# Order of work at the norms and at the ends of two attention stages in a streaming encoder layer

## What was changed

- In the norm of half 0, steps 7 and 8 move from the middle of the fourth product to its end, so the engines take up the product itself first. VectorE adds the last square of half 1 after steps 7 and 8 (`last square`).
- ScalarE and GpSimd no longer split the two next weight tiles around the last two products of the stage: ScalarE does its part after the norm's steps, and GpSimd after the middle strands of the next pair, behind INV of the second norm half.
- GpSimd otherwise does splits ahead of the strands at a product's end.
- At an attention's end, the last values (and for group 1 the last four turns and the sample values) are laid into the middle and behind the first mixing product.
- The attention of group 0 takes its tiles in the order 1, 0, 3, 2.

```diff
 def att_tiles(g):
-    return [(t, col, rows, SKEYS if rows == DEC else 128 * (4 * g.index + t + 1))
-            for t, (col, rows) in enumerate(g.tiles)]
+    order = (0, 1, 2, 3, 4) if g.sample else (1, 0, 3, 2)
+    return [(t, *g.tiles[t], SKEYS if g.tiles[t][1] == DEC else 128 * (4 * g.index + t + 1)) for t in order]
...
+def late_split(pr):
+    return any(strand[0] == "norm" and strand[2] == 0 and strand[3] >= 6 for strand in pr.end)
...
 def norm_strands(made, following, norm, alpha):
...
         at(2, "end", 6)
-        at(3, "mid", 7, 8)
-        at(3, "end", 9, 10)
+        if h == 0:
+            at(3, "end", 7, 8)
+            four[3].end.append(("last square", four[3].p))
+            at(3, "end", 9, 10)
+        else:
+            at(3, "mid", 7, 8)
+            at(3, "end", 9, 10)
...
         pair_up(memq)
+        if g.sample:
+            mixout[0].mid.append(("last turn",))
+        mixout[0].end.append(("last outputs",))
         norm_strands(mixout, memq, norm, False)
...
                         if c == 0:
+                            pe.wait_ge(nm_ready, ATT_AT[lead.g.index] + len(att_jobs(lead.g)))
                             pe.wait_ge(conv_lo_back, 16 * lead.g.index + 16)
...
+                elif kind == "last turn":
+                    turn(len(jobs) - 4)
+                    turn(len(jobs) - 3)
+                elif kind == "last outputs":
+                    if current[0].sample:
+                        values(7)
+                        turn(len(jobs) - 2)
+                        turn(len(jobs) - 1)
+                        sample_values()
+                    else:
+                        values(len(jobs) // 4 - 1)
...
                             values(n // 2 - 1)
+                        if g.sample and n == len(jobs) // 2 - 2:
+                            break
                         if n:
                             turn(2 * n)
                             turn(2 * n + 1)
-                    if g.sample:
-                        sample_values()
-                    else:
-                        values(len(jobs) // 4 - 1)
...
-                            if pr.last and not (pr is products[-1] and PLAN.segments[s + 1:] and
+                            if pr.last and not late_split(pr) and not (pr is products[-1] and PLAN.segments[s + 1:] and
                                                 PLAN.segments[s + 1][0] == "load"):
                                 split_hi(pr.tile + RING, pr)
                         for pr in prs:
                             for strand in pr.end:
                                 take_up(strand)
+                            if late_split(pr):
+                                split_hi(pr.tile + RING, pr)
...
-                if pr.j == KD - 1:
+                if pr.j == KD - 1 and h == 0:
                     add_square(pr, pr.j)
...
+                elif kind == "last square":
+                    add_square(PLAN.products[what[0]], KD - 1)
...
-                        for t, (col, rows) in enumerate(g.tiles):
-                            pool.wait_ge(s_done, 8 * t + 8)
+                        for k, (t, col, rows, _) in enumerate(att_tiles(g)):
+                            pool.wait_ge(s_done, 8 * k + 8)
...
-                        normed_first = any(strand[0] == "norm" for pr in prs for strand in pr.end)
-                        for ends in (True, False) if normed_first else (False, True):
-                            for pr in prs:
-                                if not ends and pr.last:
-                                    split_lo(pr.tile + RING)
-                                for strand in pr.end if ends else ():
-                                    take_up(strand)
+                        if any(strand[0] == "norm" and strand[2:] == (1, 0) for pr in prs for strand in pr.mid):
+                            split_lo(prs[0].tile + 2)
+                            split_lo(prs[0].tile + 3)
+                        for pr in prs:
+                            if pr.last and not late_split(pr):
+                                split_lo(pr.tile + RING)
+                        for pr in prs:
+                            for strand in pr.end:
+                                take_up(strand)
```

## What the kernel has to compute

```python
def _layer(x, ...):
    x = LN1(ALPHA * x + 0.5 * swiglu_1(x))
    proj = x @ w_mix_in                       # h, B, C, q, k, v, index queries and keys
    y_conv = B * causal_conv3(C * h)
    y_attn = dsa_attention(q, k, v, ...)      # 8 heads over the top-k keys that an index score picks
    mix = concatenate([y_conv, y_attn]) @ w_mix_out
    x = LN2(ALPHA * x + mix)
    x = LN3(ALPHA * x + mem_attention(x, mem) @ w_mem_o)
    x = LN4(ALPHA * x + 0.5 * swiglu_2(x))
```

## Baseline

| | us |
|---|---|
| median of 3 runs | 2529.94 |
| lowest and highest | 2528.02, 2529.94 |
| profiled execution, own time | 2529.03 |
| profiled execution, span | 2527.1 |
| TensorE (PE) matmul busy | 2437.4 (96%) |
| GpSimd (POOL) busy | 1376.1 (54%) |
| ScalarE (ACT) busy | 982.0 (39%) |
| VectorE (DVE) busy | 920.0 (36%) |

### Profiler output for the unedited kernel

The page is one execution under the profiler, slowest core; times in us unless marked ns, Lnnn a source line. Parts: engine busy times, 40 slices in busy tenths (PEclk is TensorE's granted clock), DMA queues, the critical chain, the costliest instruction groups (busy, mean ns, idle before and its releaser), DMA issues.

```text
span 2527.1 us, 39958 instructions
## 1 busy us (share of the span) xinstructions
PE 2437.4 (96%) x16311; PEld 2216.2 (88%) x16311; DVE 920.0 (36%) x1775; ACT 982.0 (39%) x1736; POOL 1376.1 (54%) x860
## 2 busy tenths in 40 slices
PE   8999999999999999998999999999889999999998
PEld 8888889888999999987789877888659899999998
DVE  1000002266800004277442699996364333000003
ACT  4333333543333233445543533323463435333231
POOL 4777665534666665422252676766404346666663
PEclk9999999999999999999999999999999999999999
DMA  4444532453233232533121233333402122433322
GB/s 146 123 118 117 160 92 79 136 155 103 84 93 92 84 87 78 143 103 131 38 76 34 77 99 101 118 91 94 166 1 85 50 68 82 120 109 101 92 84 69
DMA packets 425661, 245.00 MB, mean 97 GB/s; under 512 B 23008, under 2 KB 415328, under 8 KB 424720
## 3 DMA queue, kind: packets, MB, share of 16 engines
q1 hardware_dynamic: 389712, 197.88, 27.5%
q10 hardware_dynamic: 33200, 32.56, 4.0%
q0 software_dynamic: 2576, 12.07, 1.3%
HBM read 218.79 MB, written 21.74 MB: 95 GB/s over the span
## 4 chain that ended last, share of the span: by engine, by line
PE 83%; ACT 5%; DVE 4%; POOL 3%; DMA 2%; issue 2%; ACTq 0%; DVEq 0%; POOLq 0%
PE LIN L762 76%; POOL WL L2077 2%; PE TR L1091 1%; PE LIN L839 1%; ACT WH L1143 1%; PE TR L815 1%; POOL XL L2117 1%; ACT PR L1592 1%; ACT PT L1617 1%; PE LIN L1039 1%; PE TR L916 1%; DVE SC L1698 1%; DVE PR L2016 1%; DVE CB L1942 1%; PE TR L1078 1%
## 5 line engine op out<-in xcount | busy, mean ns | idle before, releaser
L2077 POOL TENSOR_TENSOR WL<-WRAW,WH 128x1024 fp32r<-128x1024 f32 (+1 forms) x378 | 889.5, 2356 | 474.4 <-ACT WH L1143 468.3
L762 PE MATMUL LIN<-XH,WH 128*128 128x256 f32 (+3 forms) x3032 | 837.6, 317 | 20.8 <-DVE Y L1766 6.4
L762 PE MATMUL LIN<-XH,WL 128*128 128x256 f32 (+3 forms) x3032 | 830.2, 314 | 0.0
L762 PE MATMUL LIN<-XL,WH 128*128 128x256 f32 (+3 forms) x3032 | 828.9, 314 | 0.0
L762 PEld LDWEIGHTS LIN<-XH,WH 128*128 128x128 f32 (+1 forms) x3032 | 528.3, 188 | 61.2 <-issue 20.4
L762 PEld LDWEIGHTS LIN<-XL,WH 128*128 128x128 f32 (+1 forms) x3032 | 528.2, 188 | 34.0
L762 PEld LDWEIGHTS LIN<-XH,WL 128*128 128x128 f32 (+1 forms) x3032 | 526.1, 188 | 33.8
L762 PE MATMUL LIN<-HH,WH 128*128 128x256 f32 (+2 forms) x1632 | 464.3, 307 | 1.7 <-POOL HL L2158 1.7
L762 PE MATMUL LIN<-HL,WH 128*128 128x256 f32 (+2 forms) x1632 | 462.1, 305 | 0.0
L762 PE MATMUL LIN<-HH,WL 128*128 128x256 f32 (+2 forms) x1632 | 461.4, 305 | 0.0
L1147 ACT ACTIVATE FG<-LIN 128x512 f32<-128x512 f32 (+3 forms) x270 | 154.9, 575 | 738.3 <-PE LIN L762 730.4
(11 more groups left out here) (200 smaller groups left out, 2049.4 us busy)
## 6 DMA issues: line engine op xcount, KB each, us to landing
WRAW<-in_ffn_gate SPq DMA_DIRECT2D x88, 512.0 KB, 3.7
WRAW<-in_ffn_up SPq DMA_DIRECT2D x88, 512.0 KB, 3.7
WRAW<-in_ffn_down SPq DMA_DIRECT2D x64, 512.0 KB, 3.8
WRAW<-in_w_mix_in SPq DMA_DIRECT2D x44, 512.0 KB, 3.8
WRAW<-in_ffn_down SPq DMA_DIRECT2D x32, 384.0 KB, 3.3
WRAW<-in_w_mix_out SPq DMA_DIRECT2D x16, 512.0 KB, 3.9
WRAW<-in_w_mem_q SPq DMA_DIRECT2D x16, 512.0 KB, 3.9
WRAW<-in_w_mem_o SPq DMA_DIRECT2D x16, 512.0 KB, 3.9
```

The lines of the kernel that those rows point to most:

```text
L762: last = pe.matmul(LIN[0:pr.rows, pr.slot, out:out + w], wt[:, pr.tile % RING, c, 0:pr.rows], x[:, c, col:col + w], start=(c == 0 and wt i ...
L2077: pool.tensor_tensor(WL[:, n % RING, 0:nk, 0:width], WRAW[:, n % 2, 0:nk, 0:width], WH[:, n % RING, 0:nk, 0:width].bitcast(F32), ALU.subtr ...
```

## Forecast, written ahead of the run

TensorE, busy 96% of the span, was taken to bound the kernel, so only its idle time could be won. 16 us in six norms plus 2 us at the second attention gave 18 us: 2512 us, range 2503 to 2522.

## On the chip

Change in run time: +0.68%.

| | kernel before | changed kernel |
|---|---|---|
| median, us | 2529.49 | 2546.62 |
| lowest to highest, us | 2528.02 to 2529.94 | 2545.88 to 2550.01 |
| profiled execution, span, us | 2527.1 | 2544.6 |

The change made the kernel slower: ratio 1.0068, 95% interval 1.0056 to 1.0080, about 17 us. The forecast was 2512 us with a range of 2503 to 2522.

A forecast was written before the change was run, and what follows sets the result against it.

The forecast's parts named there:

- The step that failed: At the norms: INV near 1288, DIAG in time, 1.2 to 1.8 us back as split wait; 2.7 us gained a norm.
- The other way to end slower: Delayed splits delay GpSimd's low parts; each norm's second pair waits 3 us or more; near 2535 us; slower 0.03.
- waits of 3.7 us a norm: TensorE's waits at each norm, for DIAG and for VectorE to read the last product, together 3.7 us.
- The wait ahead of the pair: Before the next stage's first pair, TensorE's wait for VectorE to read the last product should go: about 1.7 us.
- The split wait itself: At the next stage's third product, TensorE waits for the first postponed weight split: about 1.2 to 1.8 us.
- The attentions: Attention ends: second wins net 2 us, some 3 us hidden less about 0.8 us; first 0, within 2 us.
- the wait for the mean shift: Second attention's end: the second mixing product's mean shift waits about 0.8 us for the first output chunk, read later.
- the tile order 1, 0, 3, 2: First attention: larger first jobs and a shorter last one; the attention's net taken as 0, within 2 us.

## Afterwards

### Why the prediction was wrong

Some names first. In the second half of each norm GpSimd computes INV, VectorE makes the factors DIAG of it, and TensorE spreads DIAG between the first pair of products of the next stage and the third one. A split is GpSimd's subtraction that gives the low part WL of a weight tile, about 2.4 us long. XL is the low part of the normed input, FG a feed-forward product as ScalarE passes it on.

The forecast was a gain of 18 us from six norms (16 us) and the second attention's end (2 us). The kernel became 17 us slower, and the cause lies in the norms: in the two weight splits that GpSimd now does behind INV. With the order of all splits as before and all else changed, the kernel took 2526.78 us instead of 2546.62. With everything as changed, and only these two splits done behind DIAG and ahead of GpSimd's feed-forward work, it took 2528.38 us.

**The step that failed: with the splits behind INV, DIAG comes in time, and only a new wait of 1.2 to 1.8 us for the splits comes back.** INV did come as early against TensorE as forecast. Two things were left out.

- *VectorE and GpSimd hold each other up.* In norms 0, 1, 2 and 4 of the six, DIAG now starts at the moment when GpSimd starts a split (1295.74 and 1295.68 us in norm 2), and two DIAG take 4.66 us instead of 0.48. With GpSimd made to wait for DIAG, they took 0.48 us again, and the kernel took 2537.79 us. The wait that the change was to remove was so put back by the very splits that were moved out of its way. By the Trainium skill, page "SBUF — State Buffer", section "Who interferes with whom", VectorE's `tensor_scalar` can take a mode that needs the port pair shared with GpSimd, and then whichever of the two is first keeps the pair for its whole instruction. The trace agrees: DIAG's longest is 2383 ns, beside a split of 2.4 us, and its median 282 ns. The kernel before could have told of this: its row for DIAG has a maximum of 1457 ns (beside a split) and a median of 280 ns, and a low part XL of VectorE took 1.98 us beside a split, where the shortest took 0.43.
- *What stands between INV and the splits in GpSimd's order.* In norms 3 and 5 the next stage is the feed-forward, and GpSimd first takes up its pair's hidden product. It waits 3.83 us there for ScalarE's FG, so the split that I had put 2.4 us behind INV was done 8 us behind it, and TensorE waited 7.4 and 6.9 us. With the splits ahead of the hidden product as well (and behind DIAG), the kernel took 2528.38 us, and the longest wait for WL was 1.8 us. I had worked the sum out on one norm, whose next stage gives GpSimd nothing to do there, and multiplied by six. The other way to end slower that I had named, late low parts XL of the second half, was not the way it happened.

**The sum.** The forecast's own terms do not give its total: waits of 3.7 us a norm, less a new wait of 1.2 to 1.8 us, leave 1.9 to 2.5 us, or 12 to 15 us in six norms, where it took 2.7 and 16.

**The clock.** The forecast had no term for it. In the changed kernel's trace TensorE's granted clock fell to 1.2 GHz in each of the six norms, in that of the kernel before in one. From the start of the 7.43 us wait of norm 3 its mean over 14 us was 0.63, where the kernel before had 1.00; the products behind the wait lost 2.7 us by it, and about as much in norm 5. In norms 0, 1, 2 and 4 a short stretch at 1.2 GHz cost 1.3 to 1.8 us each against the kernel before. So of the 22 us lost in the norms some 12 us are the clock and the rest is idle time. That the short stretches come from the new idle time is not shown: with the split order of before put back, the trace has them in norms 0, 1 and 3 too (0.88 over 452 to 466 us, where the kernel before had 1.00), though TensorE waited no longer there than in the kernel before.

**The wait ahead of the pair.** TensorE starts the next stage's first pair when VectorE has read the last product. Moving steps 7 and 8 of the norm behind that reading was to win 1.7 us a norm. It won 0.65 us: the wait for VectorE fell from 9.8 to 5.9 us over six norms. VectorE still has earlier steps of the norm, and an XL held up beside a split, in front of that product. The direction was right, the term over twice too large.

**The split wait itself was nearly of the forecast's size.** With GpSimd made to wait for DIAG before the splits, and with nothing else in between, the new wait for WL was 1.93 us in norm 2, near the 1.2 to 1.8 us of the forecast.

**The attentions came to the forecast's sum, in part by luck.** The forecast was 2 us for the second (3 us hidden, less a wait of 0.8 us of the second mixing product for its mean shift) and 0 within 2 us for the first. With the attention ends alone changed, the second won 2.8 us: the waits at its end fell from 3.9 to 1.0 us, and the wait for the mean shift did not show. The first lost 0.8 us, and so the two misses cancelled. In the median of that kernel, 2528.96 against 2529.67 us of the kernel before measured beside it, no gain can be told. Whether the tile order 1, 0, 3, 2 does anything was not tried by itself; the first attention lost 0.8 to 1.3 us in the four kernels with it and 0.8 us in the one without it, so no gain of it can be seen. The clock differed there as well (0.83 over 1185 to 1215 us in the changed kernel, 0.77 in the one with the attention ends alone).

### What to carry to other kernels

When work is moved on one engine, write down that engine's whole order at the new place, once for each stage in which the pattern recurs, and what each piece there waits for; a sum made on one instance does not hold for the others. Add the terms up again before they are multiplied. When the moved work is long and on GpSimd, look which VectorE instruction will run at the same time: rows whose maximum is far above their median already tell, in the trace of before, which pairs hold each other up. And when a difference between two traces is read stage by stage, compare the granted clock of the stage first: 3.4 of the 6.2 us that one stage seemed to win were the clock.

### What the runs showed of the hardware

- Two successive VectorE instructions (DIAG) of 0.28 us each were held up by two successive GpSimd subtractions (weight splits), one by each: 4.66 us for two DIAG beside 4.65 us for two splits. VectorE did not get both done between the two splits.
- An idle time of 2.5 us in the same place was followed by a half-rate stretch (at 1.2 GHz) in one execution and not in another. Around norm 3, the kernel with the attention ends alone and the kernel before have the same order and the same 2.5 us wait for DIAG; the granted clock over 1427 to 1437 us was 0.83 in the first and 1.00 in the second:

```profile
1427.00:1437.00 10.00, 7.49 (x51) 7.28 (x51) 7.04 (x18) 6.97 (x16) 5.77 (x7) 0.83 0.19 52
```

```profile
1427.00:1437.00 10.00, 7.47 (x64) 7.26 (x63) 7.36 (x20) 7.97 (x19) 6.91 (x9) 1.00 0.23 67
```

  Such a stretch cost 1.4 to 1.6 us, and the kernel with the attention ends alone had three in norms where the kernel before had one. This is of the size of what small changes of order win here, and between these two traces it covers the gain of 2 us.
